# Stick-breaking scores from upper and lower parts of q and k in three products, with the mask behind each chunk's blocks

**Profile.** The page is one execution under the profiler, slowest core; times in us unless marked ns, Lnnn a source line. Parts: engine busy times, 40 slices in busy tenths (PEclk is TensorE's granted clock), DMA queues, the critical chain, the costliest instruction groups (busy, mean ns, idle before and its releaser), DMA issues.

```text
span 2589.9 us, 30530 instructions
## 1 busy us (share of the span) xinstructions
PE 2437.4 (94%) x12796; PEld 2029.5 (78%) x12796; DVE 1004.6 (39%) x1497; ACT 902.2 (35%) x1290; POOL 996.2 (38%) x427
## 2 busy tenths in 40 slices
PE   7999899999999899998989999997899989899998
PEld 5766776888888786667758888887888988899886
DVE  3236623622211502537136322115575444644402
ACT  4324422432222424745234322225344222422222
POOL 5323642344444341016413444452333433344442
PEclk9999999999999998999989999998999998999999
DMA  4211321233232221013312323332201222223232
GB/s 144 90 49 58 127 93 41 66 106 98 95 100 98 77 95 40 1 49 117 111 33 65 106 90 98 98 106 73 74 25 59 89 82 74 74 90 98 91 107 79
DMA packets 64009, 211.56 MB, mean 82 GB/s; under 512 B 8832, under 2 KB 13056, under 8 KB 63872
## 3 DMA queue, kind: packets, MB, share of 16 engines
q1 hardware_dynamic: 59120, 206.20, 24.5%
q10 hardware_dynamic: 4752, 3.42, 0.5%
HBM read 207.49 MB, written 2.10 MB: 81 GB/s over the span
## 4 chain that ended last, share of the span: by engine, by line
PE 83%; DVE 10%; ACT 3%; issue 2%; DMA 1%; POOL 1%; ACTq 0%; SPq 0%; DVEq 0%
PE ps L395 67%; PE ps L502 4%; DVE x L1436 2%; PE ps L712 2%; DVE u_lo L1421 2%; PE ps L661 1%; PE ps L641 1%; PE ps L728 1%; PE ps L733 1%; DMA w_land<-in_units 1%; DVE y_ffn L1434 1%; PE ps L780 1%; PE ps L746 1%; PE ps L568 1%; DVE arena L1434 1%
## 5 line engine op out<-in xcount | busy, mean ns | idle before, releaser
L2018 POOL TENSOR_TENSOR w_lo<-w_land,w_hi 128x1024 fp32r<-128x1024 f32 x384 | 951.6, 2481 | 1504.3 <-ACT w_hi L908 1504.1
L395 PE MATMUL ps<-u_hi,w_hi 128*128 128x512 f32 (+3 forms) x2560 | 831.0, 351 | 72.8 <-DVE u_lo L1421 34.6
L395 PE MATMUL ps<-u_lo,w_hi 128*128 128x512 f32 (+3 forms) x2560 | 825.4, 349 | 0.0
L395 PE MATMUL ps<-u_hi,w_lo 128*128 128x512 f32 (+3 forms) x2560 | 822.2, 348 | 0.0
L395 PEld LDWEIGHTS ps<-u_hi,w_hi 128*128 128x128 f32 x2560 | 465.6, 192 | 151.2 <-DVE u_lo L1421 40.3
L908 ACT ACTIVATE w_hi<-w_land 128x1024 fp32r<-128x1024 f32 x384 | 403.1, 1052 | 455.4 <-PE ps L395 299.1
L395 PEld LDWEIGHTS ps<-u_lo,w_hi 128*128 128x128 f32 x2560 | 463.3, 192 | 61.3 <-issue 0.2
L395 PEld LDWEIGHTS ps<-u_hi,w_lo 128*128 128x128 f32 x2560 | 463.8, 192 | 60.3
L395 PE MATMUL ps<-hid_hi,w_hi 128*128 128x512 f32 (+1 forms) x594 | 220.2, 371 | 0.0
L395 PE MATMUL ps<-hid_lo,w_hi 128*128 128x512 f32 (+1 forms) x594 | 219.7, 370 | 0.0
L395 PE MATMUL ps<-hid_hi,w_lo 128*128 128x512 f32 (+1 forms) x594 | 219.4, 369 | 0.0
(11 more groups left out here) (288 smaller groups left out, 2804.3 us busy)
## 6 DMA issues: line engine op xcount, KB each, us to landing
w_land<-in_units SPq DMA_DIRECT2D x384, 512.0 KB, 3.3
x<-in_xT SPq DMA_DIRECT2D x4, 528.0 KB, 7.2
arena<-in_memT ACTq DMA_DIRECT2D x2, 1024.0 KB, 5.3
outT<-x SPq DMA_DIRECT2D x16, 128.0 KB, 1.7
consts<-in_consts SPq DMA_DIRECT2D x1, 448.0 KB, 8.7
arena<-in_masks ACTq DMA_DIRECT2D x1, 448.0 KB, 3.5
arena<-in_consts ACTq DMA_DIRECT2D x1, 296.0 KB, 3.8
arena<-in_consts ACTq DMA_DIRECT2D x1, 256.0 KB
```

The source lines that it names most:

```text
L395: ins = pe.matmul(ps[:, bank, at:at + c1 - c0], w, rhs(k, c0, c1)[which], start=first and h == 0, stop=last and h == 2)
L2018: pool.tensor_tensor(w_lo[:, u % RING, :], w_land[:, u % LAND, :], w_hi[:, u % RING, :].bitcast(F32), ALU.subtract).then_inc(*unit_lo.up())
```

**Starting point.**

| what | before |
|---|---|
| time, median of 3 runs | 2589.03 us (2587.14 to 2599.18) |
| profiled execution: its own time | 2592.45 us |
| profiled execution: its span in the trace | 2589.9 us |
| TensorE (PE) busy over the span | 2437.4 us, 94% |
| VectorE (DVE) busy | 1004.6 us, 39% |
| ScalarE (ACT) busy | 902.2 us, 35% |
| granted TensorE clock, mean | 0.965 |

**Task.**

```python
qkv = (h @ w_qkv).reshape(B, S, 3, H, dh)          # H = 16, dh = 64, S = 512
for blk in range(S // 128):
    ...
    z = jnp.einsum('bhtd,bhsd->bhts', qb, kb) * scale
    strict = s_idx < t_idx
    log_1m = jnp.where(strict, jax.nn.log_sigmoid(-z), 0.0)
    suffix = lax.cumsum(log_1m, axis=3, reverse=True) - log_1m
    a = jnp.where(strict, jnp.exp(jax.nn.log_sigmoid(z) + suffix), 0.0)
    outs.append(jnp.einsum('bhts,bhsd->bhtd', a, vb))
```

**Change tried.** q and k of each pair of heads are split into an upper part (fp32r) and a lower part (the rest, which replaces the value in place): the first four pairs right after their projection, the other four inside the attention loop, one pair in each of its first four passes. `z` multiplies k's upper part by q's upper and q's lower part, and k's lower part by q's upper part. The two mask products of the first chunk follow that chunk's three blocks, and the end of each chunk is signalled by itself, so that `absolute` waits for its own chunk alone. `sp_lo` now lies over `sp_`; the upper parts lie in the room that frees, over `rstd_y` and `sq`, and in `u_hi` and `u_lo`.

```diff
-        sp_hi, sp_lo = halves("sp_hi", 8192, 2, SPAN), halves("sp_lo", 21504, 2, SPAN)
+        sp_hi, sp_lo = halves("sp_hi", 8192, 2, SPAN), halves("sp_lo", 16384, 2, SPAN)
+        sb_q_lo, sb_k_lo = halves("sb_q_lo", 0, 8, S), halves("sb_k_lo", 4096, 8, S)
+        split_rows = sb("sb_split", [P, 3, N], F32R, over=split_at)
+        split_hi = [split_rows[:, n, 0:S] for n in range(3)] + [halves(f"sb_split{n}", 21504 + n * S, S) for n in range(5)]
+        sb_q_hi = lambda i: split_hi[i] if i < 4 else u_hi[:, i, XS]
+        sb_k_hi = lambda i: split_hi[4 + i] if i < 4 else u_lo[:, i, XS]
...
                 def z(h, i):
                     R = slice(64 * h, 64 * h + 64)
-                    if i:
-                        pe.wait_ge(*sb_a0.at(2 * (i - 1) + h + 1))
-                    for b in (3, 1, 2, 0):
-                        if i and b == 0:
-                            pe.wait_ge(*sb_a.at(2 * (i - 1) + h + 1))
-                        pe.matmul(block(h, b), sb_kT[R, i, b * P:(b + 1) * P], sb_qT[R, i, b * P:S],
-                                  start=b != 1, stop=False, skip_group_check=True)
-                        if b != 3:
+                    products = ((sb_k_hi(i), sb_q_hi(i)), (sb_k_hi(i), sb_q_lo[:, i, :]), (sb_k_lo[:, i, :], sb_q_hi(i)))
+                    if h == 0:
+                        pe.wait_ge(*sb_split.at(4 + i + 1 if i < 4 else 2 * i + 2))
+                    for n, blocks in enumerate(((3, 1, 2), (0,))):
+                        if i:
+                            pe.wait_ge(*(sb_a0, sb_a)[n].at(2 * (i - 1) + h + 1))
+                        for b in blocks:
+                            for at, (k_, q_) in enumerate(products):
+                                pe.matmul(block(h, b), k_[R, b * P:(b + 1) * P], q_[R, b * P:S],
+                                          start=b != 1 and at == 0, stop=False, skip_group_check=True)
+                        for b in ((1, 2), (0,))[n]:
                             fill_ = sb_fill[:, 0:2 * P] if b == 1 else sb_fill[:, P:3 * P]
                             at = 3 * 512 * h + SB_PS[3 if b == 1 else b]
                             ins = pe.matmul(flat[:, at:at + 2 * P], ident_r, fill_, start=False, stop=False, skip_group_check=True)
-                    ins.then_inc(*full[3 * h].up())
-                    ready_at["sb_z", 2 * i + h] = full[3 * h].now()
+                        ins.then_inc(*full[3 * h].up())
+                        ready_at["sb_z", 2 * i + h, n] = full[3 * h].now()
...
                 def absolute(h, i, n):
-                    if n == 0:
-                        act.wait_ge(*ready_at["sb_z", 2 * i + h])
-                        if i:
-                            act.wait_ge(*ready_at["sb_sums", 2 * i + h - 2, 1])
+                    act.wait_ge(*ready_at["sb_z", 2 * i + h, n])
+                    if n == 0 and i:
+                        act.wait_ge(*ready_at["sb_sums", 2 * i + h - 2, 1])
...
             def stick_breaking():
+                def split(v, hi, lo):
+                    dve.tensor_copy(hi, v).then_inc(*dve_own.up())
+                    own()
+                    dve.tensor_tensor(lo, v, hi.bitcast(F32), ALU.subtract).then_inc(*sb_split.up())
+
                 dve.wait_ge(*rstd_at.at(4))
+                dve.wait_ge(*x_new.at(added(2, DT - 1, 1)))
+                dve.wait_ge(*x_sum.at(summed(3, 7)))
                 for o in range(DT):
                     scaled("sb_q", o, sb_qT[:, o, :], ONE, SB_D ** -0.5)
+                    if o < 4:
+                        dve.wait_ge(*emptied_at["sb_q", o])
+                        split(sb_qT[:, o, :], sb_q_hi(o), sb_q_lo[:, o, :])
                 for o in range(DT):
                     scaled("sb_k", o, sb_kT[:, o, :], ONE)
+                    if o < 4:
+                        dve.wait_ge(*emptied_at["sb_k", o])
+                        split(sb_kT[:, o, :], sb_k_hi(o), sb_k_lo[:, o, :])
...
                     if i:
                         out_lo(i - 1)
+                    if i < 4:
+                        if i == 0:
+                            dve.wait_ge(*emptied_at["sb_q", DT - 1])
+                            dve.wait_ge(*emptied_at["sb_k", DT - 1])
+                        split(sb_qT[:, 4 + i, :], sb_q_hi(4 + i), sb_q_lo[:, 4 + i, :])
+                        split(sb_kT[:, 4 + i, :], sb_k_hi(4 + i), sb_k_lo[:, 4 + i, :])
```

More of the change, by code:

```diff
@@ L197, in build @@
         rstd = sb("rstd", [P, N])
+        split_at = m.at
         rstd_y = sb("rstd_y", [P, N])
@@ L327, in build @@
         hid_at, silu_at, hid_hi_at, hid_lo_at, conv_at = (sem(n) for n in ("hid", "gate_act", "hid_hi", "hid_lo", "gate_conv"))
-        sb_c, sb_ab, sb_lo_at, sb_a0, sb_a = (
-            sem(n) for n in ("sb_consts", "sb_log1p", "sb_lo", "sb_weights0", "sb_weights"))
+        sb_split, sb_c, sb_ab, sb_lo_at, sb_a0, sb_a = (
+            sem(n) for n in ("sb_split", "sb_consts", "sb_log1p", "sb_lo", "sb_weights0", "sb_weights"))
         mix_gam, mix_exp, mix_sig, mix_clip, mix_log, mix_pool, mix_g, mix_scaled, mix_gated = (
```

**Predicted.** The prediction took TensorE to bound the attention stage. Six steady passes saving 2.6 us each (15.6) plus 5.5 us from opening and tail made 21 us, giving 2568 us, range 2559 to 2578.

**After the run.** Change in run time: -0.29%.

| what | before | after |
|---|---|---|
| time, median | 2591.12 us (14 runs, 2586.56 to 2599.18) | 2584.84 us (14 runs, 2579.56 to 2591.77) |
| ratio after to before | | 0.9971, 95% interval 0.9959 to 0.9983 |
| profiled execution: its own time | 2592.45 us | 2585.37 us |
| profiled execution: its span | 2589.9 us | 2584.1 us |
| TensorE busy over the span | 2437.4 us | 2431.1 us |

The change makes the kernel 0.29% faster, 7.5 us by the ratio, where 21 us were forecast. The stage gives 7.1 us in the two profiled executions. The rest of the kernel, whose code is the same, took 1448 to 1457 us from the end of the stage to the end of the span in the profiled executions of all kernels shown here, so its 2 us more after the change lie within that scatter.

What follows compares the result with a forecast made beforehand.

Steps and rivals of the forecast that it cites:

- TensorE sets the pace of the attention loop: Attention stage: TensorE is busy for all of a steady 15.0 us, ScalarE for 10.80 and VectorE for 8.44.
- A `z` falls from 3.7 to 2.2 us: Scores and masks of one head: 4,608 columns at 0.45 ns plus weight loads, freeing 1.5 us of TensorE each.
- A pass of 12.8 us for want of slack on ScalarE and VectorE: Loop over a head pair: 15.4 us falls to 12.8, not TensorE's 12.4, as ScalarE needs about 11.1.
- the 2.6 of the sum: Steady attention passes: each was to save 2.6 us, of the 3.0 us of TensorE freed in a pass.
- TensorE would wait for VectorE ahead of the second head's sums: Attention pass: TensorE waits for VectorE before the second head's suffix sums, so the whole 3.0 us will not arrive.
- Six passes save 15.6 us: Steady part of the attention stage: six passes at 2.6 us each save 15.6 us.
- Opening and tail give 5.5 us: Start and end of the attention stage: together save 5.5 us; opening scores shrink by more at granted clock 0.54.
- The splits cost nothing on the path: First four passes: at most four 0.69 us operations each on VectorE, off the chain; projection-stage splits lie under matmuls.
- The way to the other side, a clock that falls because TensorE waits: Attention passes: waits drop the clock to 0.54, a pass exceeds 16 us, time near 2600 us; no separate chance given.

**Why the prediction was wrong.**

The prediction said 2568 us, 21 us less than 2589; the median came out at 2584.84, and by the ratio the change saves 7.5 us. The direction was right, the size was not. The main cause: in each `z` (the scores of one head and their masks) TensorE changes four times between products of 64 rows and of 128, at about 0.2 us a change, and the prediction had no term for that. Of the 14 us that were missing in the stage, 8.3 were missing in the six steady passes (a pass is the loop over one pair of heads) and 5.7 in the opening and the tail. Step by step:

**TensorE sets the pace of the attention loop: right, and it still does.** It is busy for all 15.0 us of a steady stretch after the change too.

**A `z` falls from 3.7 to 2.2 us: this step failed.** It measured 3.06 us. The 2.2 were the columns of its products at the 0.45 ns that a column takes between products of equal rows; they left out what TensorE loses where the scores, on 64 rows, meet masks, suffix sums and the product with v, on 128. With the masks cut to the scores' own 64 rows (which leaves out the mask of half the keys), with columns and order as they were, `z` took 2.48 us. With the scores widened to 128 rows (each then the sum of both heads' scores), it took 2.28. So each pair of heads kept about 1.2 us for changes of rows around its masks, and the four changes in one `z` cost 3.06 less 2.28, 0.78 us. The Trainium skill, in "TensorEngine Tiling (Array Packing)", Key Properties, says that changing the tiling mode drains TensorE; the traces agree as far as they go, if the change from 64 to 128 rows is taken as such a change: 0.21 us from the last 64-row product to the mask, 0.12 with equal rows.

The trace of before held the hint, in the chain of waits of one `z`, products of 256 and of 512 columns:

```profile
1032.37 0.62 PE ps L712 x2
...
1033.31 1.05 PE ps L712 x2
```

The 256 columns between them cost 0.43 us, 1.68 ns each; 1,280 of these and 768 mask columns at 0.45 ns are 2.5 of the 3.7 us of a `z`. The other 1.2 us lay between the products, at six changes of rows, and the prediction let them vanish.

**What made the measured gain, then?** Mainly the order of the masks. With float32 scores as before and only the masks moved behind the chunk's blocks (with a signal for each chunk), a pass fell from 15.37 to 14.61 us and the whole to 0.9975 of the time before (0.9958 to 0.9992). The three products add 0.44 us a pass to that, down to 14.17. Taken the other way round it is the same: three products with a mask behind each block as before had passes of 14.88 us at the full clock, 0.49 below 15.37, and the order then gives 0.71. That kernel as a whole was slower than before, at 1.0040 (1.0014 to 1.0065); in its traced execution the clock fell inside the loop. In short, one stretch of 64-row products less in each `z` was worth more than the cheaper arithmetic: by the columns alone three products save 0.42 us a `z` (1,280 columns at 1.68 ns against three times 0.45), and 0.24 us was measured (3.30 against 3.06).

**A pass of 12.8 us for want of slack on ScalarE and VectorE: too low, and not yet reached.** With the scores on 128 rows, and so no change of rows from the sums to the end of `z`, a pass took 13.41 us, of which TensorE was idle for 0.73 while one head's weights, exponentials, logarithm and split ran for 6.5 us between the two heads' sums. So even a `z` of 2.28 us would have given 2.0 us a pass, not the 2.6 of the sum. That TensorE would wait for VectorE ahead of the second head's sums was right, but after the change itself this costs only 0.23 us a pass.

**Six passes save 15.6 us: 7.3.** From `z` of the second head of pair 1 to that of pair 7 (the pairs count from 0) it took 92.26 us before and 84.98 after.

**Opening and tail give 5.5 us: they gave nothing.** The opening, from the first `z` to the first of these two, took 27.7 us before and 27.3 after; the tail, from the second of them to the end of the stage, 22.2 and 22.8. What `z` gave there the clock took back. In the opening the first suffix sums began 11.2 us after the first `z`, where it had been 13.1. But the two groups of suffix sums there, which the change does not touch, took 5.5 and 5.5 us at a granted clock of 0.50 and 0.51, where they had taken 5.0 and 4.6 at 0.56 and 0.63. In the tail the last group took 5.5 us at 0.50 in place of 4.1 at 0.71, behind the same 3.04 us in which TensorE stood idle. With the scores on 128 rows these three groups ran at 0.63 and took 4.6 us each, and the opening took 24.2 us. In total the stage lost 7.3 + 0.4 - 0.6 = 7.1 us.

**The splits cost nothing on the path: right.** VectorE rose from 8.4 to 11.0 us in 15 us with two splits, four operations, in each of these passes, and TensorE stayed busy throughout; passes with splits (1032 to 1060) and without (1088 to 1103) are equally long, 14.1 to 14.2 us.

**The way to the other side, a clock that falls because TensorE waits: it did not happen in the steady passes of the change.** A fall came in the kernel with three products and a mask behind each block (0.61 over a pass), but there TensorE was busy, not waiting, so the reason given was not the one at work.

**What to carry to other kernels.**

Price a product on TensorE by its neighbours: where short products of 64 rows alternate with products of 128, count the changes of rows (here about 0.2 us each) beside the columns, and group products of equal rows before making them cheaper. When a critical engine is to give up time, work out the next loop as well; here the pass stopped at 13.4 us with `z` at 2.28, since the loop through the other two engines had closed. An order change and an arithmetic change that arrive together should be timed apart: here the order gave most of the gain.

**What the runs showed of the hardware.**

A pair of changes of rows, out and back, cost the same in float32 and in three products. `z` took 3.68 us in float32 with six changes and 3.30 with four, 3.45 in three products with six and 3.06 with four: 0.38 and 0.39 us for the pair. At a change the weight load started together with its product; between products of equal rows, where the masks were cut to 64 rows, it started 0.11 us ahead.

The granted clock differed between kernels with other rows, which had not been expected. From 996 to 1012 us of the span it was 0.50 with 64-row scores and 128-row masks, 0.53 with both on 64 rows, and 0.79 with both on 128, although TensorE's busy share was lowest in the last (11.65 of 16 us, against 15.50 and 12.05). With both on 64 rows it stayed at 0.50 to 0.53 up to 1042 us. The rows alone don't set it, as steady passes with 64-row scores and 128-row masks ran at 1.00. With three products and a mask behind each block it fell to half in the middle of the loop, with TensorE busy for 14.70 of 14.70 us. The wide spread of that kernel's ten runs goes along with the clock: its mean over the whole kernel was 0.967 in the two shortest (2589 and 2590 us) and 0.955 to 0.958 in the four longest (2612 to 2613 us). Each clock of a stretch is from one traced execution, and why the clock fell stays open.
